# Own queries in reversed order, the relative bias on 192 columns read as plain runs, another place for the queries, three gate chunks loaded earlier, and zero products ahead of the first product

**Profile.** How to read it: one execution, slowest core, us unless ns; L and a number is a source line. 1 busy time by engine, 2 the same in 40 slices (tenths; PEclk the granted TensorE clock), 3 DMA queues, 4 the chain that set the end, 5 groups by cost and what they waited for, 6 DMA issues and landing times.

```text
span 403.7 us, 4981 instructions; the slowest of 8 cores (398.2 to 403.7 us)
## 1 busy us (share of the span) xinstructions
PE 263.8 (65%) x1872; PEld 143.7 (36%) x1872; DVE 219.6 (54%) x549; ACT 104.3 (26%) x229; POOL 126.5 (31%) x103
## 2 busy tenths in 40 slices
PE   0999890999989999996765718731533333333755
PEld 0888460656556778753431102100000100000222
DVE  1653961676663554125449998549745444454452
ACT  2661413232365641021024211111101400000014
POOL 3003422186636600002250725631532523331000
PEclk9999997799999999999985555555555555555599
DMA  6989699997111049999999999999999999999980
GB/s 142 340 258 325 193 135 201 200 331 269 58 52 54 0 157 360 300 331 334 313 325 334 343 338 330 340 340 338 329 336 333 334 338 338 333 343 334 337 294 28
DMA packets 21015, 108.16 MB, mean 268 GB/s; under 512 B 2752, under 2 KB 3264, under 8 KB 12288
## 3 DMA queue, kind: packets, MB, share of 16 engines
q0 software_dynamic: 9360, 67.11, 49.2%
q1 hardware_dynamic: 11632, 40.74, 34.3%
HBM read 107.56 MB, written 1.46 MB: 270 GB/s over the span
## 4 chain that ended last, share of the span: by engine, by line
DMA 39%; PE 36%; DVE 16%; issue 5%; ACT 2%; SPq 1%; POOL 0%; DVEq 0%; ACTq 0%; POOLq 0%
DMA turned_ring<-in_experts,idx 21%; DMA query_ring<-in_experts,idx 12%; DMA w_raw<-in_w_blocks 6%; PE banks L778 6%; PE banks L543 6%; PE banks L603 2%; PE banks L604 2%; PE banks L609 2%; PE banks L605 2%; PE banks L936 2%; PE banks L611 2%; PE banks L610 2%; PE banks L679 2%; DVE turned_ring L1593 1%; DVE first_ring L1593 1%
## 5 line engine op out<-in xcount | busy, mean ns | idle before, releaser
L523 POOL DMA_INDIRECT first_ring<-in_experts,idx x30 | 35.1, 1169 | 97.0 <-DVE idx L1541 46.6
L936 PE MATMUL banks<-first_ring,spread 128*32 128x256 f32 x240 | 31.6, 618 | 43.8 <-DVE spread L1603 43.7
L1593 DVE CUSTOM_DVE_ANT_0 first_ring<-x_dup,first_ring 128x1024 f32<-128x1024 f32 x30 | 36.6, 1222 | 26.6 <-DMA first_ring<-in_experts,idx 26.6
L486 POOL TENSOR_TENSOR w_lo<-w_raw,w_hi 128x1024 fp32r<-128x1024 f32 x12 | 28.9, 2418 | 64.6 <-ACT w_hi L955 64.6
L1106 ACT ACTIVATE act_z<-z 128x1 f32<-128x1 f32 x64 | 12.9, 203 | 127.9 <-DVE z L1593 125.5
L936 PE MATMUL banks<-turned_ring,spread 128*32 128x256 f32 x192 | 24.2, 593 | 28.4 <-DVE spread L1603 28.4
L1593 DVE CUSTOM_DVE_ANT_0 turned_ring<-x_dup,turned_ring 128x1024 f32<-128x1024 f32 x24 | 29.4, 1225 | 22.8 <-DMA turned_ring<-in_experts,idx 22.8
L523 POOL DMA_INDIRECT turned_ring<-in_experts,idx x23 | 24.2, 1050 | 32.5 <-PE banks L936 20.8
L936 PEld LDWEIGHTS banks<-first_ring,spread 128*32 128x32 f32 x240 | 6.0, 138 | 67.7 <-DVE spread L1603 67.1
L936 PE MATMUL banks<-query_ring,spread 128*32 128x256 f32 x80 | 10.8, 634 | 26.4 <-DVE spread L1603 26.4
L603 PE MATMUL banks<-nT_hi,w_hi 128*128 128x512 f32 x64 | 28.0, 438 | 0.0
(11 more groups left out here) (232 smaller groups left out, 539.9 us busy)
## 6 DMA issues: line engine op xcount, KB each, us to landing
w_raw<-in_w_blocks SPq DMA_DIRECT2D x15, 512.0 KB, 8.6
wq_sb<-in_w_q SPq DMA_DIRECT2D x4, 1024.0 KB, 14.6
w_o<-in_w_out SPq DMA_DIRECT2D x4, 1024.0 KB, 13.4
w_query<-in_w_query SPq DMA_DIRECT2D x2, 2048.0 KB, 11.2
w_query_late<-in_w_query SPq DMA_DIRECT2D x2, 2048.0 KB, 14.4
w_g_early<-in_w_gate SPq DMA_DIRECT2D x1, 2560.0 KB
x_sb<-in_x SPq DMA_DIRECT2D x4, 512.0 KB, 10.3
rel_bias<-rel_skew SPq DMA_DIRECT2D x2, 1024.0 KB
```

Of the source, the lines that this page charges most:

```text
L486: nc.gpsimd.tensor_tensor(w_lo[:, s, :], w_raw[:, b % RAW_RING, :], w_hi[:, s, :].bitcast(F32), ALU.subtract).then_inc(lo_made, 1)
L523: nc.gpsimd.indirect_dma_start(out=gathered_rows(j, 0, 2 * D), out_offset=None, in_=experts, in_offset=bass.IndirectOffsetOnAxis(ap=idx[:, ...
L936: t = nc.tensor.matmul(banks[quarter(r), Y_BANKS[j // GROUP_PICKS], 0:QUARTER_D], spread[:, j % 2, :], gathered_rows(j, D + r * QUARTER_D, ...
L1593: nc.vector.tensor_tensor_reduce(out=rows_in, in0=x_dup[j // GROUP_PICKS][:], in1=rows_in, scale=1.0, scalar=0.0, op0=ALU.mult, op1=ALU.ad ...
```

**Old kernel.**

- timed runs, median (lowest to highest): 405.38 us (405.32 to 405.71)
- profiled execution, its span on the slowest core (all cores): 403.7 us (398.2 to 403.7)
- busy: TensorE products, VectorE, ScalarE, GpSimd: 65%, 54%, 26%, 31%
- chain that ended last: transfers, TensorE, VectorE, issue: 39%, 36%, 16%, 5%
- bytes moved, mean rate: 108.16 MB, 268 GB/s

**Task.**

```python
n = rms_norm(x, mix_norm)
qf, kf, vf, f_logit, qd, kd, vd = split(n @ w_in)        # 1024 -> six parts of 512, and 8 forget logits
# group A, 8 heads of 64: QK-norm, forget gate, causal by token
cf = cumsum(log_sigmoid(f_logit + b_f))
o_f = softmax(where(key <= query, qf kf^T / 8 + cf[t] - cf[s], -1e30)) @ vf
# group B, 8 heads, two halves of 32: QK-norm, causal by chunks of 64, bias by distance
bias = rel_bias_table[t5_bucket(key - query)]            # 32 buckets; all distances from 128 on share one
a = smap(qd1, kd1) - lam * smap(qd2, kd2)                # smap: masked softmax of q k^T * 32**-0.5 + bias
o_d = rms_norm(a @ vd) * (1 - lambda_init)
h = x + concat(o_f, o_d) @ w_out
h += peer(rms_norm(h))     # 8 heads, top 16 of 128 x 128 product keys: gathers rows of expert_in, expert_out
h += sigmoid(rms_norm(h) @ w_gate) * (p @ w_ple)
```

**Modification.** The own queries stand in reversed order, so a query's shifted bias is a plain run of the row and the copy into shifted rows falls away. The table's entry of the far bucket is subtracted, which leaves zero beyond 128 tokens back, so that the bias is read and masked on the last 192 columns alone; the maximum of a score of group B is taken in two passes. Block 6 is issued before the bias row, not after it. The queries, the turning of the queries and the pairs of group A come later among the key units; the queries' squares move to ScalarE, and one scaling by the tokens' norm is taken into the epsilon of the queries' norm. Of the eight gate chunks, three are loaded behind block 13 into a buffer of their own, three with the first expert weights and two last (before: five and three). Twelve products of zeros run before the first chunk. The last lines of the diff are the table of buckets that the host makes.

```diff
-REL_COLS = SEQ + OWN
-SKEW = OWN * (REL_COLS + 1)
+NEAR = OWN + MAX_DIST
+FAR = SEQ - NEAR
+REL_COLS = NEAR + OWN
...
-EARLY_GATES = 5
+FIRST_GATES, EARLY_GATES = 3, 6
...
+ZERO_PRODUCTS = 12
...
+        w_g_first = sb("w_g_first", [P, FIRST_GATES, D])
...
-        rel_bias = sb("rel_bias", [P, HEADS, SEQ])
+        rel_bias = sb("rel_bias", [P, HEADS, NEAR])
...
+        FOX_AT = (((3, 2), (3, 7), (4, 4)), ((3, 4), (4, 3), (5, 0)), ((4, 1), (4, 7), (5, 2)), ((5, 1), (5, 6), (6, 0)))
...
-                sp.wait_ge(rel_out, 2)
+                load_block(K_BLOCK + 2)
+                sp.wait_ge(rel_out, 1)
                 sp.dma_start(rel_rows, rel_sb[:]).then_inc(rel_moved, 16)
-                load_block(K_BLOCK + 2)
                 sp.dma_start(f_mask[:], own_masks[0]).then_inc(mask_in, 16)
                 sp.dma_start(d_mask[:], own_masks[1]).then_inc(mask_in, 16)
-                sp.wait_ge(rel_moved, 16)
-                copies = bass.AP(rel_skew.tensor, 0, [[REL_COLS + 1, OWN], [SKEW, HEADS], [1, REL_COLS]])
-                rows = bass.AP(rel_rows.tensor, 0, [[0, OWN], [REL_COLS, HEADS], [1, REL_COLS]])
-                sp.dma_start(copies, rows).then_inc(rel_moved, 16)
                 load_block(K_BLOCK + 3)
                 for r in range(QUARTERS):
                     sp.dma_start(peer_row[quarter(r)], peer_rows[r].partition_broadcast(GROUP)).then_inc(late_in, 16)
                 sp.dma_start(h[:].rearrange("p g n -> p (g n)"), x_own).then_inc(late_in, 16)
                 load_block(K_BLOCK + 4)
-                sp.wait_ge(rel_moved, 32)
+                sp.wait_ge(rel_moved, 16)
                 sp.wait_ge(f_done, 1)
                 for half in range(2):
-                    skewed = bass.AP(rel_skew.tensor, OWN - 1, [[REL_COLS, OWN], [SKEW, HEADS], [1, SEQ]])
-                    sp.dma_start(rel_bias[half * OWN:(half + 1) * OWN], skewed).then_inc(rel_moved, 16)
+                    runs = bass.AP(rel_rows.tensor, 0, [[1, OWN], [REL_COLS, HEADS], [1, NEAR]])
+                    sp.dma_start(rel_bias[half * OWN:(half + 1) * OWN], runs).then_inc(rel_moved, 16)
                 sp.wait_ge(q_ps, 1)
+                gates = w_gate.rearrange("(c p) n -> p c n", p=P)
                 for b in range(K_BLOCK + 5, BLOCKS):
                     load_block(b)
                     if b < K_BLOCK + 9:
                         load_out_weights(b - K_BLOCK - 5)
+                    if b == K_BLOCK + 9:
+                        sp.dma_start(w_g_first[:], gates[:, 0:FIRST_GATES, :]).then_inc(wg_in, 16)
...
-                sp.dma_start(w_g_early[:], gates[:, 0:EARLY_GATES, :]).then_inc(wg_in, 16)
+                sp.dma_start(w_g_early[:], gates[:, FIRST_GATES:EARLY_GATES, :]).then_inc(wg_in, 16)
...
+                nc.gpsimd.memset(c_rows[:].bitcast(F32), 0.0).then_inc(filled, 1)
...
-                    if 1 <= n <= PAIRS:
-
-                        if n == 1:
-                            pool.wait_ge(rel_moved, 64)
+                    if n in (2, 3):
+
+                        if n == 2:
+                            pool.wait_ge(rel_moved, 48)
                             pool.wait_ge(mask_in, 32)
-                        heads = rel_bias[:, 2 * n - 2:2 * n, :]
-                        nc.gpsimd.tensor_tensor(heads, heads, d_mask[:].unsqueeze(1).to_broadcast([P, 2, SEQ]),
+                        heads = rel_bias[:, PAIRS * (n - 2):PAIRS * (n - 1), :]
+                        nc.gpsimd.tensor_tensor(heads, heads, d_mask[:, FAR:].unsqueeze(1).to_broadcast([P, PAIRS, NEAR]),
                                                 ALU.add).then_inc(bias_ready, 1)
...
+                def zero_products(n):
+
+                    pe.wait_ge(filled, 1)
+                    for _ in range(n):
+                        t = nc.tensor.matmul(banks[:, ROW_BANK, :], c_rows[:, 0:P], c_rows[:], start=True, stop=True)
+                    t.then_inc(zeros_done, 1)
...
-                after(K_UNIT, 7, queries)
-                after(K_UNIT, 7, own_forget)
-                after(K_UNIT, 7, key_means, 0)
-                after(K_UNIT + 1, 7, turn_queries)
-                for n in range(2 * PAIRS):
+                after(K_UNIT + 1, 5, key_means, 0)
+                after(K_UNIT + 1, 7, queries)
+                after(K_UNIT + 2, 3, key_means, 1)
+                after(K_UNIT + 2, 7, own_forget)
+                after(K_UNIT + 2, 7, turn_queries)
+                for n, (score_at, turn_at, values_at) in enumerate(FOX_AT):
+                    if n >= 2:
+                        after(K_UNIT + n + 1, 3, key_means, n)
+                    after(K_UNIT + score_at[0], score_at[1], pair_scores, n)
+                    after(K_UNIT + turn_at[0], turn_at[1], turn_weights, n)
+                    after(K_UNIT + values_at[0], values_at[1], fox_values, n)
+                for n in range(PAIRS, 2 * PAIRS):
                     u = K_UNIT + n
-                    if n:
-                        after(u + 1, 3, key_means, n)
-                    after(u + 2, (0 if n else 2) if n < PAIRS else SCORE_AT, pair_scores, n)
-                    after(u + 2, (5 if n else 7) if n < PAIRS else TURN_AT, turn_weights, n)
-                    if n < PAIRS:
-                        after(u + 3, 0, fox_values, n)
+                    after(u + 1, 3, key_means, n)
+                    after(u + 2, SCORE_AT, pair_scores, n)
+                    after(u + 2, TURN_AT, turn_weights, n)
                 after(VD_UNIT + 2, 0, diff_values, 0)
                 after(VD_UNIT + 2, 6, diff_values, 1)
                 after(VD_UNIT + 3, 5, diff_values, 2)
+                zero_products(ZERO_PRODUCTS)
...
+                def query_squares():
+                    act.wait_ge(q_ps, 1)
+                    nc.scalar.activation(q_sq[:], banks[:, Q_BANK, :], ACT.Square).then_inc(q_step, 1)
+
                 def query_inverse():
-                    act.wait_ge(q_step, 3)
-                    nc.scalar.activation(q_ms[:, 2, :], q_ms[:, 1, :], ACT.Ln, bias=eps[:]).then_inc(q_rt, 1)
+                    act.wait_ge(q_step, 2)
+                    act.wait_ge(own_ms, 1)
+                    nc.scalar.activation(q_ms[:, 2, :], q_ms[:, 1, :], ACT.Ln, bias=own_eps).then_inc(q_rt, 1)
...
-                    if n:
-                        weights(n - 1)
+                    if n >= 2:
+                        weights(0 if n == 2 else n - 1)
                     for b in BLOCKS_BESIDE.get(n, ()):
                         high_part(b)
+                    if n == 1:
+                        query_squares()
                     if n < 2 * PAIRS:
                         key_inverse(n)
-                    if n == 0:
+                    if n == 1:
                         query_inverse()
+                    if n == 2:
+                        weights(1)
                     if PAIRS <= n < 2 * PAIRS:
                         key_high_rows(n)
...
-                nc.vector.tensor_tensor(n_own[:], x_raw[:, :, OWN_AT:],
+                nc.vector.tensor_tensor(n_own[:], x_raw[:, :, SEQ - 1:OWN_AT - 1:-1],
...
-                    if not fox_pair and g == 0:
-                        dve.wait_ge(bias_ready, n - PAIRS + 1)
-                    nc.vector.tensor_tensor_reduce(out=p_sb[:, s % P_RING, :],
-                                                   in0=banks[:, S_BANKS[n % 2 if fox_pair else g], :],
-                                                   in1=f_mask[:] if fox_pair else rel_bias[:, 2 * (n - PAIRS) + g, :],
-                                                   scale=1.0, scalar=LOWEST, op0=ALU.add, op1=ALU.max,
+                    if not fox_pair:
+
+                        if g == 0:
+                            dve.wait_ge(bias_ready, (n - PAIRS) // 2 + 1)
+                        head, near = 2 * (n - PAIRS) + g, top_near[:, s - PAIRS:s - PAIRS + 1]
+                        for first, last, added_to, found in ((0, FAR, d_mask[:, 0:FAR], top[:, s:s + 1]),
+                                                             (FAR, SEQ, rel_bias[:, head, :], near)):
+                            t = nc.vector.tensor_tensor_reduce(out=p_sb[:, s % P_RING, first:last],
+                                                               in0=banks[:, S_BANKS[g], first:last], in1=added_to,
+                                                               scale=1.0, scalar=LOWEST, op0=ALU.add, op1=ALU.max,
+                                                               accum_out=found)
+                        t.then_inc(s_max, 1)
+                        dve.wait_ge(s_max, s + 1)
+                        nc.vector.tensor_scalar(shift[:, s:s + 1], top[:, s:s + 1], near, -1.0, ALU.max,
+                                                ALU.mult).then_inc(s_shift, 1)
+                        return
...
                 key_norm(0)
+                query_means()
+                sign_of_tiles()
                 scale_queries()
-                sign_of_tiles()
+                key_norm(1)
```

(118 more changed lines are left out.)

1 line of the change is left out of this document (removed).

**Effect.** The kernel now needs 1.2% less time.

The changed kernel takes 400.74 us (median of 5 runs, 399.98 to 407.55), beside 405.71 us for the kernel before (405.32 to 410.02). The ratio is 0.9878, with an interval of 0.9848 to 0.9909: faster by 1.2%, some 5 us, where 16.3 us and a range of 383 to 396 us had been forecast.

A forecast was written before the change was run, and what follows sets the result against it. TensorE was taken to set the pace in the first 80 us and transfers in the expert stage behind 175 us; 405.4 - 12.8 (front) - 3.5 (gate chunks) = 389.1, say 389.0 us, range 383.0 to 396.0.

The forecast's parts named there:

- the two waits: First 80 us: TensorE's waits of 10.6 us before turning the queries and 1.6 us before the queries go, 12.2 us.
- the slow products behind them: After the stall, about seven products at 0.43 us instead of 0.23 cost 1.4 us more, which goes too.
- the packing of group A's pairs: Front: four forget pairs packed between units 3 and 6; with the split bias's added passes, 3 us taken off the gain.
- the way to 407 us: Rival: in-order engines stall about 3 us in five packed units, TensorE loses its clock, ending at 407 us; slower 0.04.
- the front's forecast: First 80 us, paced by TensorE: about 15.8 us gained, less 3 us taken off, leaves 12.8 us.
- the zero products' 2.2 us: Kernel start: zero products run in the idle start, returning most of 2.2 us, as the first twelve products take 4.88 us.
- their 3.5 us: Late expert stage: three gate chunks, 1.57 MB at 319 GB/s, move into an earlier gap; 4.9 us, counted as 3.5.
- A stage mean of 0.94: Expert stage behind 175 us: transfers set the pace, at 319 GB/s and a share of 0.94.
- The split bias: Front: it adds eight passes, counted with the packed pairs in the 3 us taken off.

**Why the prediction was right in its direction and wrong in its size.**

The forecast was 389.0 us (383.0 to 396.0), and 400.74 was measured: 5 us of gain in place of 16.3.

**The cause of the gain was seen, with one name wrong.** The prediction said that TensorE's waits of 10.6 us ahead of the turned queries and 1.6 us ahead of the queries would go, because a block of key weights was queued behind the bias. Both went. It was block 7 rather than block 6: block 7 was issued at 48.95 us, right behind the copy into shifted rows (48.26), and landed 18.10 us later. In the changed kernel it was issued at 48.57 us, with no copy ahead of it, and its cast began 6.1 us later. That block 7 no longer stands behind the copy is the main cause of the measured gain of 5 us: with blocks 6 and 7 issued ahead of the bias, the copy kept and nothing else changed, the kernel ran at 0.9894 of the time before (0.9852 to 0.9937), while the whole change ran at 0.9878 (0.9848 to 0.9909). The prediction counted the two waits and the slow products behind them in full, 13.6 us. That was too much: with the blocks first alone the gain is 4.3 us by the ratio, as 3.3 us turn into a wait for the forget gate's columns and 1.3 of the 1.6 us stay with the queries in their old place.

**The step that failed is the packing of group A's pairs.** The prediction took off 3 us for it; one line of the new order alone cost 4 to 7 us. VectorE's queue runs in order, and in the new order the copy of pair 0's output stands ahead of the maximum of pair 2's scores. VectorE stood 6.28 us at that copy until TensorE had made the output at 87.8 us, with the scores ready from 83.3 us on; ScalarE's weights and then its key inverse came behind the maximum, and TensorE waited 2.3 us for the weights and 1.4 us for the key norm, then ran its products at 0.43 us instead of 0.23. With that one line of VectorE's order moved up, the kernel ran at 0.9704 (0.9660 to 0.9747). That is 7 us below the changed kernel by the ratios, and 3.8 and 4.9 us below two variants timed beside it, one without the zero products and one with the gate chunks late. The last value units began at 124.45 us instead of 130.85. On the base of before (405.7 us) the ratio gives 393.7 us, inside the forecast range. A part of the 7 us may be a granted clock of 0.81 on cores 0 to 3, which only the traced execution of the changed kernel shows: they began the last value units about 4 us behind cores 4 and 5, which had 1.00 there. How much it took from the measured gain stays open. The danger of the packing had been named, stalls in the packed units with a loss of the clock, but as the way to 407 us; it came in part and was priced too low in the sum.

**That the gain comes near the front's forecast with the line moved is in part luck.** With the old places of queries and pairs and all else changed the kernel ran at 0.9787 (0.9740 to 0.9835), some 4 us below the one with the two blocks first alone. These 4 us come from the rest of the change, for which the prediction had booked no gain in the front but the zero products' 2.2 us, and they fill a part of what the waits did not return. Which part gives them was not tried. With the line moved the whole gain is 12.0 us by the ratio, beside 12.8 us forecast for the front.

**The zero products gave nothing measurable of their 2.2 us.** They did bring the clock up: on core 1 the first twelve products began at 8.56 us and were through by 11.6, 3.0 us instead of 4.88. Then TensorE waited 1.6 us for the low part of the forget weights, which came behind tokens that landed at 11.4 us. The gain turned into that wait there. Without the zero products the kernel ran at 0.9824 (0.9791 to 0.9858), not slower; the first key product came at 36.15 us, with them at 36.3 to 37.05 us.

**The gate chunks gave nothing measurable of their 3.5 us.** The prediction kept most of the time that their 1.57 MB take, though it said that some may turn into idle transfers. Most did: 10 to 20 us behind the output product's start the share of transfers on core 5 is 0.74 in the changed kernel and 0.99 before, 1.2 MB less. The choice of experts, which sets when the gathers start, runs no earlier for it: the first gather starts 49.45 us behind the first product of the last value units, 49.4 us before the change (medians of the cores). With the three chunks loaded late again the kernel ran at 0.9874 (0.9812 to 0.9937), no slower within the interval. A stage mean of 0.94 was taken as a limit for each of its stretches.

**The split bias shows no harm, and the smaller bias some good.** Two passes of 0.49 and 0.35 us replace one of 0.69. GpSimd's four additions of the mask (2.4 to 2.8 us each) became two of 1.8 us, and VectorE's casts of the queries, 2.5 us each where they met those additions, took 0.4 to 1.4 us. This was only read from the traces, not tried alone.

**What to carry to other kernels.**

Before a schedule is packed, write out each in-order engine's queue and ask of every wait what stands ready behind it: here one line on an engine busy 53% of the time was worth 1 to 1.7%. Price the end of a wait by what comes next on the same engine, not by its length alone: 10.6 us of waiting gave back 4.3 where the next chain was close. Bytes moved out of a saturated stage save time only if a transfer ends that stage's chain in the stretch where they stood: here 1.2 MB less left the gathers' start where it was.

**What the runs showed of the hardware.**

- VectorE's small operations can stretch to the length of GpSimd's. With blocks 6 and 7 issued early, writes of 8 x 512 elements that took 0.41 and 0.68 us took 2.39 and 2.71 us while GpSimd subtracted two blocks of 128 x 1024 (5.74 us for both). The Trainium skill's page "SBUF — State Buffer", section "Who interferes with whom", says that the two engines share a port pair by an exclusive lock and that the loser blocks; the trace agrees in that the second stretched operation ends about with GpSimd's second (53.28 + 2.71 = 55.99 us against 49.70 + 5.74 = 55.44). GpSimd's two took longer too, 2.87 us each against 2.39 alone.
- In the changed kernel's traced execution the granted clock was 0.81 on cores 0 to 3 from 24 to 33 us, neither of the two usual levels (1.2 and 2.4 GHz), with products at 0.26 us against 0.23; from 60 to 66 us it was 0.81 on cores 0 to 3, 6 and 7, while cores 4 and 5 had 1.00. The traces of the kernel before and of the five experiments show 0.81 on no core. The Trainium skill's page "TensorE: Matmul & The Clock Gate", Part 1, names a limiter that holds a whole die at 13/16 of the clock. The level of 0.81 agrees with it; that two cores of a die had 0.81 while the other two had 1.00 does not, and the measurement decides. Why it came in this kernel's execution alone stays open.
- On core 1 of the changed kernel TensorE stood 2.3 us and, after 0.6 us of products, 1.4 us, between 90 and 94 us. The granted clock was 1.00 up to 92 us and 0.50 (the lower level, 1.2 GHz) from 94 to 98 us; products took 0.43 us there, so the waits cost more than their length.
